# Compression of paged keys and values in three rounded passes over two sequences at a time, with its first loads begun earlier

**Trace summary.** How to read it: one execution, slowest core, us unless ns; L and a number is a source line. 1 busy time by engine, 2 the same in 40 slices (tenths; PEclk the granted TensorE clock), 3 DMA queues, 4 the chain that set the end, 5 groups by cost and what they waited for, 6 DMA issues and landing times. The chain is left out here.

```text
span 2071.7 us, 26793 instructions
## 1 busy us (share of the span) xinstructions
PE 1848.6 (89%) x9832; PEld 1586.5 (77%) x9832; DVE 1039.9 (50%) x1928; ACT 837.6 (40%) x1702; POOL 185.4 (9%) x334
## 2 busy tenths in 40 slices
PE   5996995979888997949969996999999999999997
PEld 4896873668677775738847885999998999989996
DVE  3532244857677875445434343544445544464444
ACT  4310222536566665232126442433334433343443
POOL 0001202114333321010000000000000000000000
PEclk8998796977889998969979998999999999999998
DMA  5513604400000002133012110333334333344431
GB/s 183 199 45 74 152 4 132 124 9 1 1 1 1 1 1 76 56 136 124 1 61 93 51 61 11 133 122 123 134 139 161 124 122 121 121 159 156 153 130 66
DMA packets 110649, 184.56 MB, mean 89 GB/s; under 512 B 19248, under 2 KB 80112, under 8 KB 110471
## 3 DMA queue, kind: packets, MB, share of 16 engines
q1 hardware_dynamic: 90495, 156.32, 22.0%
q0 software_dynamic: 8080, 25.26, 3.7%
q10 hardware_dynamic: 11968, 1.58, 0.6%
HBM read 174.64 MB, written 12.73 MB: 90 GB/s over the span
## 5 line engine op out<-in xcount | busy, mean ns | idle before, releaser
L2406 DVE TENSOR_TENSOR mlp_dn_lo<-top_w_out_raw,mlp_dn_hi 128x1024 fp32r<-128x1024 f32 x96 | 117.6, 1225 | 299.5 <-ACT mlp_dn_hi L2329 299.5
L2246 PE MATMUL mlp_psU<-mlp_xT_hi,mlp_up_hi 128*128 128x384 f32 (+1 forms) x768 | 253.9, 331 | 5.3 <-DVE mlp_up_lo L2400 5.3
L2246 PE MATMUL mlp_psU<-mlp_xT_lo,mlp_up_hi 128*128 128x384 f32 (+1 forms) x768 | 252.1, 328 | 0.0
L2246 PE MATMUL mlp_psU<-mlp_xT_hi,mlp_up_lo 128*128 128x384 f32 (+1 forms) x768 | 252.0, 328 | 0.0
L2329 ACT CAST mlp_dn_hi<-top_w_out_raw 128x1024 fp32r<-128x1024 f32 x96 | 100.6, 1048 | 267.4 <-PE mlp_acc L2268 187.4
L2268 PE MATMUL mlp_acc<-mlp_dn_hi,mlp_h_hi 128*128 128x512 f32 x512 | 199.4, 389 | 0.0
L2268 PE MATMUL mlp_acc<-mlp_dn_hi,mlp_h_lo 128*128 128x512 f32 x512 | 199.2, 389 | 0.0
L2268 PE MATMUL mlp_acc<-mlp_dn_lo,mlp_h_hi 128*128 128x512 f32 x512 | 199.2, 389 | 0.0
L2246 PEld LDWEIGHTS mlp_psU<-mlp_xT_hi,mlp_up_hi 128*128 128x128 f32 x768 | 145.0, 189 | 9.4 <-issue 3.3
L2246 PEld LDWEIGHTS mlp_psU<-mlp_xT_lo,mlp_up_hi 128*128 128x128 f32 x768 | 145.1, 189 | 3.1
L2246 PEld LDWEIGHTS mlp_psU<-mlp_xT_hi,mlp_up_lo 128*128 128x128 f32 x768 | 145.0, 189 | 0.0
(11 more groups left out here) (399 smaller groups left out, 3974.0 us busy)
## 6 DMA issues: line engine op xcount, KB each, us to landing
top_w_out_raw<-in_w_up SPq DMA_DIRECT2D x48, 1024.0 KB
top_w_out_raw<-in_w_down SPq DMA_DIRECT2D x48, 1024.0 KB
cross_mem<-in_cache_mem_kv SPq DMA_DIRECT2D x8, 1024.0 KB, 4.9
qkv_w_raw<-in_w_in SPq DMA_DIRECT2D x8, 652.0 KB, 5.9
mem_w_raw<-in_w_mkv SPq DMA_DIRECT2D x8, 512.0 KB, 4.9
cmp_raw<-in_cache_cmp_kv SPq DMA_DIRECT2D x32, 128.0 KB
cmp_raw<-in_cache_cmp_kv POOLq DMA_DIRECT2D x32, 128.0 KB, 6.6
smp_sel<-in_cache_sel_kv SPq DMA_DIRECT2D x32, 128.0 KB
```

What stands on the lines that cost most here:

```text
L2246: m = nc.tensor.matmul(psU[n % 2][:, 0:w], a[:, u % 2, c, :], b[:, g % 2, c, 0:w], start=(c == 0 and n_pass == 0), stop=(c == KC - 1 and n ...
L2406: nc.vector.tensor_tensor(dn_lo[:, u % 2], dn_raw[:, k, a, :], dn_hi[:, u % 2].bitcast(F32), ALU.subtract).then_inc(s_dl, 1)
```

**Starting point.**

| | before |
|---|---|
| time, median of 3 runs (lowest to highest) | 2075.46 us (2073.04 to 2078.39) |
| the profiled execution: its own time, its span | 2073.38 us, 2071.7 us |
| PE, PEld busy | 1848.6 us (89%), 1586.5 us (77%) |
| DVE, ACT, POOL busy | 1039.9 us (50%), 837.6 us (40%), 185.4 us (9%) |
| mean granted TensorE clock | 0.927 |
| compress: first page issue, last write | 195.5 us, 328.8 us |
| mean granted clock, 270 to 310 us, and 310 to 329 us | 1.00, 0.51 |
| DVE reciprocal of one sequence's hidden values (L660) | 1.75 us |
| POOL copy of 128x1024, of 128x256 (L1181, L1183) | 1.04 us, 0.40 us |
| POOL and SyncE: one page issue to the next | 1.13 us, 0.94 us |

**Computes.**

```python
def compress(kv, pe, w1, w2):            # kv: B x 1024 x 2 x 2 x 64
    # ch: chunks of 16 tokens; a window is chunk n and chunk n + 1
    # h = gelu( (window + pe) . w1 ), 2048 -> 64, for keys and for values
    # out = h . w2,                   64 -> 64
    ...
```

**Modification.** The loads of the first two sequences and of the weights are issued by SyncE in the input projection, behind its weight loads. Later pages are split five to SyncE and three to GpSimd. GpSimd pairs the columns. Each transposed tile is written as a rounded high part (ScalarE) and a remainder (VectorE), and so are the weights; a product is three fp32r passes over two sequences. Three PSUM buffers hold transposed tiles in place of two. The second products of the sample sequences wait for the first four batches alone.

```diff
+                if ahead is not None:
+                    ahead(sp)
...
+CMP_RAW = 3
+N_SP = 5
...
+    def load_pages(self, eng, q, pages, loaded):
+        cache = self.t["cache_cmp_kv"][0].rearrange("n (p r) u g d -> n p (r u g d)", r=2)
+        half = PAGE // 2
+        for n in pages:
+            page = eng.value_load(self.table[0:1, q * DB + n:q * DB + n + 1], min_val=0, max_val=cache.shape[0] - 1)
+            dst = self.raw[q % CMP_RAW][half * (n % 2):half * (n % 2) + half, n // 2].rearrange("p r c d -> p (r c d)")
+            eng.dma_start(dst, cache[bass.DynSlice(page, 1)].rearrange("a p f -> (a p) f")
+                          ).then_inc(loaded[q % CMP_RAW], 16)
+
+    def load_ahead(self, eng):
+        self.load_pages(eng, 0, range(PAST // PAGE), self.s_raw)
+        for c in range(2):
+            for r in range(2):
+                src = self.t["w_cmp1"][0, c].rearrange("(r j p) h -> r p j h", r=2, p=P)[r]
+                eng.dma_start(self.w1[:, c, :, r, :], src).then_inc(self.s_c, 16)
+            for k in range(2):
+                eng.dma_start(self.w2[:, c, k * HD:(k + 1) * HD], self.t["w_cmp2"][0, c]).then_inc(self.s_c, 16)
+        for c in range(2):
+            eng.dma_start(self.pe_t[:, c, :], self.t["pe_cmp"][0, c].rearrange("l d -> (l d)").rearrange("(j p) -> p j", p=P),
+                          allow_slow_non_contiguous=True).then_inc(self.s_pl, 16)
+        self.load_pages(eng, 1, range(PAST // PAGE), self.s_raw)
...
+        psT = [ph.ps(f"psT{k}", [P, 4, P]) for k in range(3)]
...
-                load_pages(sp, 0, s_raw)
+                for q in range(RAW - 1, DB):
+                    if q >= RAW:
+                        sp.wait_ge(s_pair, 4 * (q - RAW + 1))
+                    ahead.load_pages(sp, q, range(N_SP), s_raw)
                 sp.wait_ge(s_pair, 4 * (DB - RAW + 1))
                 sp.wait_ge(s_stored, 16 * n_stored)
...
+                sp.dma_start(raw[DB % RAW][:, :, :, :, :].rearrange("p k r c d -> p k (r c d)"), own).then_inc(s_raw[DB % RAW], 16)
             @block.gpsimd
             def _(pool):
-                load_pages(pool, 1, s_raw_odd)
+                n = PAST // PAGE
+                ahead.load_pages(pool, RAW - 1, range(N_SP, n), ahead.s_raw_pool)
+                for q in range(n_seq):
+
+                    by_sp, by_pool = 0, 0
+                    for s in range(q % RAW, q + 1, RAW):
+                        by_sp += 1 if s == DB else n if s < RAW - 1 else N_SP
+                        by_pool += 0 if s == DB or s < RAW - 1 else n - N_SP
+                    pool.wait_ge(s_raw[q % RAW], 16 * by_sp)
+                    if by_pool:
+                        pool.wait_ge(ahead.s_raw_pool[q % RAW], 16 * by_pool)
+                    for k in range(4):
+                        if q >= 2:
+                            pool.wait_ge(s_tr, 4 * (q - 2) + k + 1)
+                        nc.gpsimd.tensor_copy(paired[:, q % 2, k], raw[q % RAW][:, k].rearrange("p r c d -> p c r d")
+                                              ).then_inc(s_pair, 1)
+                    if q + RAW < DB:
+                        pool.wait_ge(s_pair, 4 * (q + 1))
+                        ahead.load_pages(pool, q + RAW, range(N_SP, n), ahead.s_raw_pool)
...
+                        pe.wait_ge(s_pair, u + 1)
+                        if u >= 3:
+                            pe.wait_ge(s_rl, u - 2)
...
+                def products(v):
+                    n_q = len(batches[v])
+                    pe.wait_ge(s_rl, 4 * (batches[v][-1] + 1))
+                    if v == 0:
+                        pe.wait_ge(s_wl, 2)
+                    if v >= 2:
+                        pe.wait_ge(s_z, v - 1)
+                    for c in range(2):
+                        for j in range(n_j):
+                            for n_pass, (a, b) in enumerate(((w1_hi, rT_hi), (w1_hi, rT_lo), (w1_lo, rT_hi))):
+                                m = nc.tensor.matmul(psU[v % 2][:, c, :, 0:n_q, :], a[:, c, j, :],
+                                                     b[:, v % 2, NG * c:NG * c + NG, j, 0:n_q, :],
+                                                     start=(j == 0 and n_pass == 0), stop=(j == n_j - 1 and n_pass == 2))
+                    m.then_inc(s_u, 1)
+
+                for v in range(n_b):
+                    transposes(2 * v)
+                    if v:
+                        products(v - 1)
+                    if v == 1:
...
+                    if 2 * v + 1 < n_seq:
+                        transposes(2 * v + 1)
+                products(n_b - 1)
+
+                pe.wait_ge(s_ge, n_b - 1)
...
+                pe.wait_ge(s_ge, n_b)
...
+                def hi(q):
+                    v = q // 2
+                    for k in range(4):
+                        u = 4 * q + k
+                        act.wait_ge(s_tr, u + 1)
+                        if v >= 2:
+                            act.wait_ge(s_u, v - 1)
+                        n = P // n_j
+                        nc.scalar.copy(rT_hi[:, v % 2, :, :, q % 2, k * n:(k + 1) * n],
+                                       psT[u % 3][:, :, :].rearrange("p c (m j) -> p c j m", j=n_j)).then_inc(s_rh, 1)
+
+                def weight_hi(c):
+                    act.wait_ge(s_c, 16 * 8)
+                    nc.scalar.copy(w1_hi[:, c, :, :], w1[:, c, :, :, :].rearrange("p j r h -> p j (r h)")).then_inc(s_wh, 1)
...
+                def lo(q):
+                    v = q // 2
+                    n = P // n_j
                     for k in range(4):
...
+                        u = 4 * q + k
+                        dve.wait_ge(s_rh, u + 1)
+                        if v >= 2:
+                            dve.wait_ge(s_u, v - 1)
+                        at = (slice(None), v % 2, slice(None), slice(None), q % 2, slice(k * n, (k + 1) * n))
+                        nc.vector.tensor_tensor(rT_lo[at], psT[u % 3][:, :, :].rearrange("p c (m j) -> p c j m", j=n_j),
+                                                rT_hi[at].bitcast(F32), ALU.subtract).then_inc(s_rl, 1)
+
+                def weight_lo(c):
+                    dve.wait_ge(s_wh, c + 1)
+                    nc.vector.tensor_tensor(w1_lo[:, c, :, :], w1[:, c, :, :, :].rearrange("p j r h -> p j (r h)"),
+                                            w1_hi[:, c, :, :].bitcast(F32), ALU.subtract).then_inc(s_wl, 1)
+
...
+                for v in range(n_b + 2):
+                    if v < n_b:
+                        lo(2 * v)
+                    if v == 0:
+                        weight_lo(0)
+                    if 0 <= v - 2:
+                        gelu_argument(v - 2)
+                    if 2 * v + 1 < n_seq:
+                        lo(2 * v + 1)
+                    if v == 0:
+                        weight_lo(1)
+                    if 0 <= v - 2:
+                        gelu(v - 2)
+                    if v == 1:
                         dve.wait_ge(s_pe, 1)
...
+                        nc.vector.tensor_copy(pe_b[:, :], psE).then_inc(s_peb, 1)
                         dve.wait_ge(s_peb, 1)
...
+                    if 0 <= v - 1 < n_b:
+                        hidden(v - 1)
...
+        ahead_scope = top.ctx.enter_context(ExitStack())
+        cmp_in = CompressInputs(nc, ahead_scope, t, table)
...
+                                  wait_stores=False, ahead=cmp_in.load_ahead)
...
+                compress(nc, t, ident, cmp_in, o, ck_s, cv_s, ck_hi, ck_lo, cv_p, stored[2], n_kv_stores)
+                ahead_scope.close()
+                aT = mixed.sb("aT", [P, 4, TOK], side="right")
```

More of the change, by code:

```diff
@@ L449, in _, with __init__ @@
                     dve.wait_ge(s_d, g + 1)
-def compress(nc, t, ident, table, o, ck_s, cv_s, ck_hi, ck_lo, cv_p, s_stored, n_stored):
+CMP_RAW = 3
+N_SP = 5
+class CompressInputs:
+    def __init__(self, nc, ctx, t, table):
+        ph = Phase(nc, ctx, "cmpin")
+        self.t, self.table = t, table
+        self.raw = [ph.sb(f"raw{k}", [P, 4, 2, 2 * NG, HD], side="right") for k in range(CMP_RAW - 1)]
+        self.w1 = ph.sb("w1", [P, 2, STRIDE // 2, 2, HD], side="right")
+        self.w2 = ph.sb("w2", [HD, 2, 2 * HD], side="right")
+        self.pe_t = ph.sb("pe_t", [P, 2, STRIDE], side="right")
+        self.s_raw = [ph.sem(f"pages_slot{k}_loaded") for k in range(CMP_RAW)]
+        self.s_raw_pool = [ph.sem(f"late_pages_slot{k}_loaded") for k in range(CMP_RAW)]
+        self.s_c = ph.sem("weights_loaded")
+        self.s_pl = ph.sem("pe_loaded")
+    def load_pages(self, eng, q, pages, loaded):
[18 more added lines that the diff above has]
+        self.load_pages(eng, 1, range(PAST // PAGE), self.s_raw)
@@ L459, in compress @@
+def compress(nc, t, ident, ahead, o, ck_s, cv_s, ck_hi, ck_lo, cv_p, s_stored, n_stored):
     n_seq = DB + 1
-    pairs = PAGE // 2
     n_j = STRIDE // 2
-    RAW = 3
+    RAW = CMP_RAW
+    w1, w2, pe_t, s_raw, s_c, s_pl = ahead.w1, ahead.w2, ahead.pe_t, ahead.s_raw, ahead.s_c, ahead.s_pl
```

(182 more changed lines are left out.)

18 lines of the change are left out of this document (1 added, 17 removed).

**Estimate beforehand.** The prediction took TensorE to bound the stage's steady part; 7 us at the start, about 25 over nine sequences, 10 at the end and a few from the first two turns made about 45 us: 2029 us, range 2009 to 2050.

**Effect.** Run time went down by 1.1%.

| | before | after |
|---|---|---|
| time, median (lowest to highest), 4 runs each | 2075.19 us (2073.04 to 2078.39) | 2051.26 us (2050.18 to 2054.38) |
| ratio to the kernel before, 95% interval | | 0.9886 (0.987 to 0.9901) |
| profiled execution: own time, span | 2073.38, 2071.7 us | 2052.10, 2050.5 us |
| compress: first transpose | 206.67 us | 201.16 us |
| first product | 215.69 us | 218.28 us |

The account below looks back on a forecast made before the run.

Parts of the forecast that it names:

- The products of two sequences fall from 15.2 to about 6 us: Compression, TensorE: 48 rounded passes of two sequences take about 6 us instead of 15.2 and stop being the bound.
- VectorE then sets 16 us for two sequences, and nine sequences save about 25 us: Steady turns: remainders, gelu and waiting make 16 us per two sequences, against 20.8; nine sequences save 2 to 3 each.
- Rounding helps: TensorE's products: a rounded pass of 256 columns should take about 0.12 us, priced from 436 columns every 0.19 us.
- 7 us at the start, and a few from the first two turns: Stage start: early loads begin the first pairing some 7 us sooner; the first two turns, without gelu, save a few.
- 10 us at the end: Stage end: the second products of the samples overlap the last gelu, worth about 10 us.
- The clock gives back 10 us at worst: TensorE: shorter passes leave more gaps, so a lower clock may give back 10 us, the low end of the saving.
- GpSimd nearly paces: Compression, GpSimd: three issues and four copies need about 6 us a sequence, so it nearly sets the pace too.

**Why the prediction had the direction right and the size wrong.**

The main cause of the gain is the layout in which ScalarE and VectorE write the transposed tiles: a product then reads 64 neighbouring values, where it read every eighth. With only this put into the kernel before, the time fell by 26 us (ratio 0.9875, 0.9844 to 0.9906), as much as the whole change brought (0.9886), and fp32 products took 3.74 us a sequence in place of 7.62. With only this taken out of the changed kernel, the time rose by 14 us. The prediction did not speak of it; it priced the products by the rounded passes of another stage.

Two terms: a batch is two sequences multiplied together, an even and an odd one, and a turn is the time from one batch's products to the next one's.

- *The products of two sequences fall from 15.2 to about 6 us.* Right in size at full clock: a pass started every 0.12 us, and the first batch took 5.9 us. What brought it was for the most part not the rounding. By the distance of starts two sequences took 14.9 us before (2 x 7.44), 7.1 with the layout alone, 6.9 in plain fp32 products over both, and 5.9 in rounded passes. In that order 7.7 of the 9.0 us are layout, 0.2 the joint product and 1.0 the rounding. The order matters: with every eighth value read, rounded passes over both took 10.6 us where fp32 took 14.9.
- *VectorE then sets 16 us for two sequences, and nine sequences save about 25 us.* This is the step that failed. Products started 20.16 us apart, 20.8 before, and the seven sequences behind the first two saved 5.0 us in all, where 2 to 3 us each were forecast. The terms that the forecast named, 5.5 us of remainders, 7 of gelu and 6 of waiting for the products, already add up to 18.5 us and not to 16. VectorE was busy for 11.58 us of the turn and waited for the rest, and it waited for more than the products. A turn is a ring of waits, in which each piece starts when the last one ends, and the forecast left out the way back: after the gelu come the hidden sum, ScalarE's square and the first tiles of the next batch, 3.8 us in all. The last odd tiles took 4.0 us where four remainders alone are 2.8. The products took 7.8 us where 6 were forecast, since they ran partly at half clock after TensorE had been idle for 6.8 us. With the gelu's end moved under the products, and no work less, the turn fell to 14.4 us and the time by 12 us.
- *Rounding helps.* In the changed kernel it cost about 17 us: without it the kernel took 2035.2 us (0.9802, 0.978 to 0.9823). It saved 1 us of TensorE's time a batch and put eight remainders of 0.69 us on VectorE, half of them between the products and the end of the gelu, so that the gelu no longer ran under the products. Most of the cost is that place and not the work: with rounding kept and the gelu's end moved, 12 of the 17 us came back, and the interval (0.9801 to 0.9853) overlaps that without rounding.
- *7 us at the start, and a few from the first two turns.* This nearly came out. The pairing began 5.7 us sooner and the transposes 5.5. The first products began 2.6 us later, as they now wait for two sequences and their remainders, but they cover both, and were done 13.7 us before the second product of the kernel before; the share forecast for these two sequences, of the start, the first turns and the 25 us together, was some 15 us. With the first loads asked for in the stage again the time rose by about 6 us (0.9914), at the edge of the noise, and the first products began 7.8 us later.
- *10 us at the end.* From the last product to the last write 19.3 us became 11.8: 7.5 us.
- *The clock gives back 10 us at worst.* With TensorE's gap filled by 40 idle transposes in two turns the granted clock rose from 0.74 to 0.91 and 0.99, the turns stayed at 19.4 us, and the time fell by about 5 us, within overlapping intervals. Another 5 us of the stage's 26.2 were lost again in the sample attention behind it, where the clock rose later than before. The guess is not refuted; its price stays open.
- *GpSimd nearly paces.* Its copy of a tile took 0.61 us, as estimated. In the steady turns it waits for TensorE, not the other way round.

Of the 45 us forecast the span got 21.2. By an estimate from these numbers about 14 were missed in the steady turns, 2 in the first two sequences, 2.5 at the end, and 5 were lost behind the stage, which the sum had no term for.

By the runs, in one order: the layout put into the kernel before took 26 us off (to 0.9875); everything else but the rounding, that is two sequences in one product, pairing on GpSimd, early loads, the other split of the pages, the third buffer and the new tail, took 15 more (to 0.9802); rounding gave 17 back (to 0.9886). Together that is 24 us. Taken off last, the layout is worth 14 and not 26, so these shares hold for this order alone, and the 15 us were not split further but for the early loads.

**What to carry to other kernels.**

Look at the stride of the moving operand before changing the arithmetic of a product: the copy out of PSUM wrote the tile in another order here at no measured cost, and that halved the fp32 products. Put alone into the kernel before, that one edit was worth as much as the whole change. When a stage gets shorter on its bounding engine, write down the whole ring of waits in program order, with every hand-over priced, and count an engine's idle time as room for work that is now elsewhere in the ring. A precision split has to pay for its remainders at the place where they stand: here it saved 1 us a batch on TensorE once the tiles were contiguous, and put work of VectorE into the ring.

**What was not expected of the hardware.**

- Reading every eighth value (32 bytes apart) held TensorE back at full clock: an fp32 instruction of 128 columns took 0.23 us strided (273.55 to 280.99 us for 32) and 0.11 us contiguous (256.84 to 260.41 us for 32); a rounded pass of 256 columns 0.22 and 0.12 us. The Trainium skill, page "Advanced Engine Details and Errata", section "SBUF Cachelines", says that SBUF has lines of 16 bytes and that accesses which each fall in another line pay a penalty. The traces agree in sign and show the size for these two forms.
- At the lower clock level the stride cost next to nothing. At a granted clock of 0.50 strided passes started 0.22 us apart (265.16 and 265.38 us in the changed kernel with the layout undone) and contiguous ones 0.21 us (257.97 to 261.17 us for 15, in the changed kernel). So the strided passes went no faster at the higher clock, and the contiguous ones nearly twice as fast. Timeline and windows of the kernel with the layout undone:

```profile
265.16 0.40 PE L599 MATMUL cmp_psU<-cmp_rT_hi,cmp_w_lo 128*128 128x256 f32 x1
265.38 0.40 PE L599 MATMUL cmp_psU<-cmp_rT_hi,cmp_w_hi 128*128 128x256 f32 x1
```

```profile
264.90:266.00 1.10, 1.10 (x7) 1.10 (x6) 0.42 (x1) 0.59 (x1) 0.61 (x1) 0.50 0.05 15
268.00:270.00 2.00, 2.00 (x11) 1.89 (x10) 0.00 (x0) 0.21 (x1) 0.00 (x0) 1.00 0.00 0
```

- A product in fp32 is two instructions and in rounded parts three. Over 256 contiguous columns that made 6.9 us against 5.9 us for 16 products (250.28 to 257.19, 218.28 to 224.21), so the split gained 14% on TensorE, not the factor that comparing a strided fp32 row with a contiguous rounded one suggests.
- VectorE's remainder and ScalarE's copy took 0.692 and 0.586 us for 128x512 where they take the tile apart by position, reading every eighth value of PSUM and writing runs of 16, and 0.691 and 0.586 us where they keep its order (medians of 36): the permuted copy cost nothing.
